# Expert slabs fetched into the inverses' places; GpSimd's addend and mask work moved; channel norm's sums moved forward

## The diff under test

- `KR` and `BG` of the second direction move to other addresses of the arena, and the order in which the experts' slabs take their places changes.
- SyncE issues expert slabs 1 to 4 when the second halves' inverses are read, slab 5 when `y(0, 1)` is full, slabs 6 and 8 to 11 when all of `y` is, 12 to 14 after `mix`. Before, slab 1 and all after it waited for `mix`.
- TensorE forms the channel norm's sum of squares (`cv_var`) ahead of `y(1, 1)`; VectorE takes the mean and centres ahead of the evictions of `sa` and before the taps' place in round 22.
- GpSimd's addend (`group_norm`) waits for the last tap. Its copy of the masks waits for `relu` 1 of the MLP, and the copies of the memory keys and values stand behind it; its edges of `RAW` stand behind the small vectors.
- In the first block's attention, the cuts 17 and 18 (slabs of `fo` and `ao`) stand later on ScalarE and VectorE. In `scalar`, `in_step(0)` gives its cut after the evictions.

```diff
@@ -318,8 +318,8 @@
         RHS = [region(51 + 1.5 * d, 384) for d in range(2)]
         KD = [region(54 + 3 * d, 3, 256) for d in range(2)]
         SA = [region(60 + 1.5 * d, 384) for d in range(2)]
-        KR = [region(106 + 12 * d, 6, 2, 128) for d in range(2)]
-        BG = [region(112 + 12 * d, 6, 2, 128) for d in range(2)]
+        KR = [region(124 - 6 * d, 6, 2, 128) for d in range(2)]
+        BG = [region(112 - 6 * d, 6, 2, 128) for d in range(2)]
         VN = region(130, 2, 384)
         BGN = [region(16 + 3 * d, 2, 384) for d in range(2)]
         ST = [region(22 + 0.75 * d, 3, 64) for d in range(2)]
@@ -403,7 +403,7 @@
         home.insert(PLACE["mk", 0], 0)
         home.insert(PLACE["mv", 0], 1)
         used = [2 + (ND - 2 + i) % NRING for i in range(NRING)]
-        first = [used[0]] + list(range(7, 13)) + [21] + list(range(13, 18)) + used[1:] + [18, 20, 19]
+        first = [used[0], 14, 15, 16, 10, 13, 8, 21, 9, 11, 12, 17, 7] + used[1:] + [18, 20, 19]
         again = [i for i in first if i != 21]
         for j in range(len(EXPERT)):
             home.append(first[j] if j < len(first) else again[(j - len(first)) % len(again)])
@@ -1188,13 +1188,13 @@
                     sa(1, 0)
                     sa(1, 1)
                     y(1, 0)
+                    b = take("cv_var")
+                    pe.wait_ge(*at("cv_sq", 0))
+                    dot(b[:, 0:256], [(ones, CSQ[:, c, :]) for c in range(3)]).then_inc(*fin("cv_var"))
                     y(1, 1)
                 elif i == 23:
                     y_rest(1, 0)
                     y_rest(1, 1)
-                    b = take("cv_var")
-                    pe.wait_ge(*at("cv_sq", 0))
-                    dot(b[:, 0:256], [(ones, CSQ[:, c, :]) for c in range(3)]).then_inc(*fin("cv_var"))
                     out_first()
                 for m in (1, 0):
                     if 24 <= i < 28:
@@ -1429,8 +1429,6 @@
                     s = u // 2
                     if u % 2 == 0 and u:
                         cut(9 + s)
-                    elif u == 15:
-                        cut(17)
                     if u % 2 == 0:
                         copy_out(("g", s), TH[:, 2 * s:2 * s + 2, :], two_blocks(("g", s)), ACT.Tanh, 0.5)
                     elif s % 4 == 3:
@@ -1444,12 +1442,13 @@
                 if 1 <= u <= 16 and (u - 1) % 2:
                     ac.wait_ge(*full(("yf", 1) if u - 1 < 3 else ("o", u - 4)))
                     copy_out(("pt", u - 1), PT[:, (u - 1) % 3, :], bank(("pt", u - 1))[:, :])
-                if u == 16:
-                    cut(18)
+                if u == 15:
+                    cut(17)
             for qt in range(2):
                 ac.wait_ge(*full(("ya", qt)))
                 act(half(YAH[:, :, qt * 128:(qt + 1) * 128]),
                     bank(("ya", qt))[:, :].rearrange("p (c t) -> p c t", c=4), ACT.Copy).then_inc(*mark("ya_act", qt))
+            cut(18)
 
 
             for c in (19, 20, 21):
@@ -1501,13 +1500,18 @@
 
             ac.wait_ge(*eaten(("m2", 15)))
 
-            def in_step(s):
+            def in_cut(s):
                 n = WIN2.index(s)
                 if n == 0:
                     cut(58)
                     cut(59)
                 elif 2 <= n <= 7:
                     cut(58 + n)
+
+            def in_step(s):
+                n = WIN2.index(s)
+                if s:
+                    in_cut(s)
                 key = ("win2", s)
                 ac.wait_ge(*full(key))
                 for j in range(2):
@@ -1597,6 +1601,7 @@
             in_step(9)
             key_rest()
             in_step(0)
+            in_cut(0)
             up(0)
             two(mem_exp, 0)
             in_step(4)
@@ -2293,6 +2298,11 @@
                     dv.wait_ge(*full(key))
                     e.tensor_copy(Y[:, 0, :], bank(key)[:, 0:384]).then_inc(*out_of(key))
                 elif i in (19, 22):
+                    if i == 22:
+                        dv.wait_ge(*full("cv_mean"))
+                        ts(CM, bank("cv_mean")[:, 0:256], 1.0 / 384, None, MUL).then_inc(*out_of("cv_mean"))
+                        dv.wait_ge(*emptied("cv_mean"))
+                        tt(CA, CA, CM.unsqueeze(1).to_broadcast([128, 3, 256]), SUB).then_inc(*mark("cv_dve", "centred"))
                     key = ("sa", i // 22, 0)
                     dv.wait_ge(*full(key))
                     e.tensor_copy(SA[0], bank(key)[:, 0:384]).then_inc(*out_of(key))
@@ -2312,12 +2322,7 @@
                     triangles(1, (i - 10) // 3, (i - 10) % 3)
                 for k in ((0, 1) if i == 0 else (i + 1,) if i < 17 else range(3 * i - 33, min(3 * i - 30, 31))):
                     conv_tap(k)
-                if i == 22:
-                    dv.wait_ge(*full("cv_mean"))
-                    ts(CM, bank("cv_mean")[:, 0:256], 1.0 / 384, None, MUL).then_inc(*out_of("cv_mean"))
-                    dv.wait_ge(*emptied("cv_mean"))
-                    tt(CA, CA, CM.unsqueeze(1).to_broadcast([128, 3, 256]), SUB).then_inc(*mark("cv_dve", "centred"))
-                elif i == 23:
+                if i == 23:
                     mean_eps("cv_var", CR, 1.0 / 384, 1e-5)
                     inverse("cv_var", CR)
                     tt(CA, CA, CR.unsqueeze(1).to_broadcast([128, 3, 256]), MUL).then_inc(*mark("cv_dve", "norm"))
@@ -2507,21 +2512,22 @@
 
 
             po.wait_ge(*loaded["mask"])
+            po.wait_ge(*at("relu", 1))
             e.tensor_copy(maskt, MF).then_inc(*mark("mask_pool", 0))
             po.wait_ge(*emptied("kh"))
             po.wait_ge(*full(("ya", 1)))
             e.tensor_copy(KH2, KH).then_inc(*mark("kv_pool", "k"))
             po.wait_ge(*emptied("vh"))
             e.tensor_copy(VH2, VH).then_inc(*mark("kv_pool", "v"))
-            po.wait_ge(*eaten(("m2", 15)))
-            for edge in (0, 257):
-                e.memset(RAW[:, :, edge:edge + 1], 0.0).then_inc(*mark("edge_pool", 0))
             tt(c0, smu[:, 0, :], smu[:, 1, :], ADD).then_inc(*mark("small_pool", "sum"))
             po.wait_ge(*now("small_pool"))
             ts(c0, c0, -1.0, 1.0, MUL, ADD).then_inc(*mark("small_pool", "c0"))
             ts(hw[:, 0:6], pk("dw0"), 0.5, 0.0, MUL, ADD).then_inc(*mark("small_pool", "dw"))
             ts(hw[:, 6:12], pk("ia0"), 0.5, 0.0, MUL, ADD).then_inc(*mark("small_pool", "hw"))
             ts(omka, pk("ka"), -1.0, 1.0, MUL, ADD).then_inc(*mark("small_pool", "ka"))
+            po.wait_ge(*eaten(("m2", 15)))
+            for edge in (0, 257):
+                e.memset(RAW[:, :, edge:edge + 1], 0.0).then_inc(*mark("edge_pool", 0))
 
 
             def key_decay(d):
@@ -2602,6 +2608,8 @@
             for d in range(2):
                 for h in range(6):
                     e.memset(LQ1[d][h], 0.0).then_inc(*mark("zero_pool", ("lq", 1, d) if h == 5 else ("lq1", d, h)))
+            for c in range(3):
+                po.wait_ge(*at("cv_dve", ("tap", 30, c)))
             for m in (1, 0):
                 group_norm(m)
             po.wait_ge(*at("cv_sq", 1))
@@ -2655,19 +2663,30 @@
 
 
             fetch(ND)
-            sp.wait_ge(*at("cv_pool", "mix"))
-            fetch(ND + 1)
+            for d in range(2):
+                sp.wait_ge(*full(("x", 1, 6, d)))
+                sp.wait_ge(*full(("bgn", d, 1)))
+                for n in range(2):
+                    sp.wait_ge(*emptied(("lq", 1, d, 2, n)))
+            for j in range(1, 5):
+                fetch(ND + j)
+            sp.wait_ge(*full(("y", 0, 1, 0)))
+            fetch(ND + 5)
             sp.wait_ge(*y_full(0, 1))
             sp.wait_ge(*y_full(1, 1))
             sp.wait_ge(*emptied("bonus"))
             for m in range(2):
                 sp.wait_ge(*emptied(("gup", m)))
-            for j in (2, 3, 4, 5, 6, 8, 9, 10, 11, 12):
+            for j in (6, 8, 9, 10, 11):
+                fetch(ND + j)
+            sp.wait_ge(*at("cv_pool", "mix"))
+            fetch(ND + 12)
+            for j in (13, 14):
                 fetch(ND + j)
             for m in range(2):
                 sp.wait_ge(*full(("mix", m)))
             fetch(ND + 7)
-            for j in range(13, 17):
+            for j in (15, 16):
                 fetch(ND + j)
             sp.wait_ge(*eaten(("wo2", 3)))
             sp.wait_ge(*full(("x3", 1, 3)))
```

## The computation

```python
def conformer_conv(pc, conv_w, conv_b, ln_g, ln_b):
    val, gate = jnp.split(pc, 2, axis=-1)
    u = val * jax.nn.sigmoid(gate)
    u = lax.conv_general_dilated(u, conv_w[:, None, :], window_strides=(1,),
        padding=[(CONV_PAD, CONV_PAD)], ..., feature_group_count=CONV_WIDTH) + conv_b
    mu = jnp.mean(uf, axis=-1, keepdims=True)
    var = jnp.mean(jnp.square(uf - mu), axis=-1, keepdims=True)
    uf = (uf - mu) * lax.rsqrt(var + LN_EPS) * ln_g + ln_b
    return jax.nn.silu(uf)

def rwkv7_bidirectional(...):
    ...
    y = ((y - mu) * lax.rsqrt(var + GN_EPS) * lnx_g + lnx_b)
    y = (y + bonuses[0] + bonuses[1]).reshape(B, S, RWKV_WIDTH) * g

def expert_choice_ffn(h, w_router, w_gate, w_up, w_down):
    aff = jax.nn.softmax(h @ w_router, axis=-1)
    gates, idx = lax.top_k(jnp.swapaxes(aff, 1, 2), cap)       # 32 tokens for each of 16 experts
    xe = jax.vmap(lambda hb, ib: hb[ib])(h, idx)
    hid = jax.nn.silu(einsum(xe, w_gate)) * einsum(xe, w_up)   # 1024 x 1024 each, 16 experts
    ye = einsum(hid, w_down) * gates[..., None]
    return jnp.zeros_like(h).at[bidx, idx].add(ye)
```

## Where the time went without the edit

| | before |
|---|---|
| time, median of 3 runs | 1200.1 us (1199.68 to 1200.41) |
| profiled execution, its own time | 1196.62 us |
| profiled execution, its span | 1194.8 us |
| TensorE busy | 998.6 us, 84% of the span |
| VectorE busy | 483.1 us |
| ScalarE busy | 327.2 us |
| GpSimd busy | 101.3 us |
| moved by DMA | 312.62 MB, mean 262 GB/s |

### Profiler output for the unedited kernel

One profiled execution on the slowest core, in us unless ns is written; L12 is line 12 of the kernel. 1 busy time (PEld: TensorE's weight loads), 2 busy tenths in 40 slices (PEclk: granted clock), 3 DMA queues, 4 the chain that ended last, 5 costly groups with the idle time before them and its releaser, 6 DMA issues.

```text
span 1194.8 us, 18043 instructions
## 1 busy us (share of the span) xinstructions
PE 998.6 (84%) x7984; PEld 697.8 (58%) x7984; DVE 483.1 (40%) x739; ACT 327.2 (27%) x512; POOL 101.3 (8%) x118
## 2 busy tenths in 40 slices
PE   5989999989999999999999999966666665666566
PEld 4789777688899999898877878410100111011022
DVE  3583344465666644478889655200000000000012
ACT  2533333333455443365444123100000000000002
POOL 0091200001100000001421310000000000000000
PEclk9999999989899999999999899987777788777879
DMA  9823466734355554533300049999999999999996
GB/s 388 323 80 121 181 254 242 264 121 149 117 189 182 212 177 176 177 133 114 107 4 3 2 171 421 420 422 422 422 420 422 422 422 421 421 422 420 422 421 261
DMA packets 43134, 312.62 MB, mean 262 GB/s; under 512 B 4784, under 2 KB 5040, under 8 KB 5552
## 3 DMA queue, kind: packets, MB, share of 16 engines
q1 hardware_dynamic: 42768, 309.89, 65.0%
q10 hardware_dynamic: 288, 1.57, 0.3%
HBM read 310.40 MB, written 1.05 MB: 261 GB/s over the span
## 4 chain that ended last, share of the span: by engine, by line
PE 53%; DMA 34%; DVE 7%; ACT 3%; issue 2%; POOL 1%; SPq 1%; DVEq 0%; ACTq 0%
PE bank L518 38%; DMA arena<-w_gu 11%; DMA arena<-w_ed 7%; DMA ring<-w_gu 5%; PE bank L534 4%; PE bank L930 3%; PE bank L522 3%; DMA constt<-w_ed 3%; DMA ring<-w_ed 2%; DMA constt<-w_gu 2%; DMA packt<-w_gu 2%; DVE arena L1777 2%; ACT arena L1331 1%; PE bank L702 1%; DVE half L1777 1%
## 5 line engine op out<-in xcount | busy, mean ns | idle before, releaser
L518 PE MATMUL bank<-half 128*128 128x256 f32 x3328 | 418.5, 288 | 11.1 <-DVE half L1777 8.3
L518 PEld LDWEIGHTS bank<-half 128*128 128x128 f32 x3328 | 410.9, 195 | 22.6 <-issue 12.3
L1331 ACT ACTIVATE arena<-bank 128x512 f32<-128x512 f32 (+4 forms) x202 | 95.6, 515 | 575.1 <-PE bank L522 298.6
L534 PE MATMUL bank<-arena 128*32 128x512 f32 x968 | 157.1, 746 | 84.9 <-DMA arena<-w_gu 55.1
L1777 DVE TENSOR_TENSOR half<-ring,half 128x2048 fp32r<-128x2048 f32 x66 | 151.5, 2297 | 116.6 <-ACT half L1331 116.6
L534 PEld LDWEIGHTS bank<-arena 128*32 128x32 f32 x968 | 24.5, 121 | 204.2 <-DMA arena<-w_gu 116.7
L1331 ACT ACTIVATE half<-ring 128x2048 fp32r<-128x2048 f32 x66 | 125.7, 1906 | 52.2 <-PE bank L518 46.0
L534 PE MATMUL bank<-ring,arena 128*32 128x512 f32 x600 | 95.0, 730 | 34.8 <-DMA ring<-w_gu 21.0
L1777 DVE TENSOR_TENSOR arena<-bank,arena 128x256 f32<-128x256 f32 (+2 forms) x72 | 37.6, 524 | 175.4 <-PE bank L518 169.2
L1782 DVE TENSOR_SCALAR arena<-arena 128x256 f32<-128x256 f32 (+1 forms) x21 | 7.3, 356 | 244.8 <-ACT arena L1331 244.8
L518 PE MATMUL bank<-arena 128*128 128x64 f32 (+3 forms) x432 | 75.4, 333 | 10.4 <-ACT arena L1331 6.9
(11 more groups left out here) (154 smaller groups left out, 668.3 us busy)
## 6 DMA issues: line engine op xcount, KB each, us to landing
arena<-w_gu SPq DMA_DIRECT2D x80, 1024.0 KB, 26.7
arena<-w_ed SPq DMA_DIRECT2D x41, 1024.0 KB, 27.5
ring<-w_gu SPq DMA_DIRECT2D x33, 1024.0 KB, 27.0
ring<-w_m SPq DMA_DIRECT2D x32, 1024.0 KB, 4.8
ring<-w_ada SPq DMA_DIRECT2D x24, 1024.0 KB, 6.9
ring<-w_win SPq DMA_DIRECT2D x18, 1024.0 KB, 4.8
ring<-w_ed SPq DMA_DIRECT2D x18, 1024.0 KB, 27.2
ring<-w_gate SPq DMA_DIRECT2D x8, 1024.0 KB, 5.0
```

Source lines behind the costliest of these rows:

```text
L518: x = e.matmul(dst, l, r, start=start and j == 0, stop=stop and j == last)
L534: x = e.matmul(b[32 * q:32 * q + 32, :], left[q], wv[:, q, :], start=(k == 0), stop=(k == 7), tile_position=(0, 32 * q))
L1331: return e.activation(dst, src, func, bias=bias, scale=scale)
```

## Timing with the edit

New time over old: 0.9846, so faster.

The changed kernel takes 1180.97 us (median of 4 runs, 1179.06 to 1181.91), the kernel before 1199.89 us beside it (1196.79 to 1200.41): the ratio is 0.9846, 95% interval 0.9824 to 0.9867. The profiled execution took 1179.06 us, its span is 1177.3 us against 1194.8.

The account below looks back on a forecast made before the run. TensorE's serial chain to the first expert product at 749 us, then gapless expert slabs at 421 GB/s, set the end. Terms 4.0 + 3.0 + 2.05 + 3.0 - 0.6 = 11.5 us gave 1188.5 us, range 1182 to 1196.5.

Parts of the forecast that it names:

- The early slabs: Expert slabs fetched ahead of mix: only 20 places, full before the first expert product either way; worth below 1 us.
- The cuts behind the evictions: Attention's end: TensorE waits behind cuts on ScalarE and VectorE, 5.5 us with those between; moving the cuts gains 4.0 us.
- The masks out of the MLP's start: GpSimd's masks copy stretches VectorE's products; removing it gains about 2 us, plus 1 us of the half clock that follows.
- The convolution's taps on VectorE without GpSimd's addend beside them: Nine taps, 8.31 us beside the addend, end over 4 us sooner alone; TensorE's wait of 2.05 us goes.
- the clock behind it: After TensorE's wait for the taps, clock 0.50 for some 11 us; up to 5.9 us return, half counted, 3.0.
- The channel norm's sum ahead of TensorE's last products of the recurrence: The norm's sum ahead of y(1, 1) moves the last y back by its own 1.5 us; 0.6 us lost.
- The way to slower: Later addend and norm hold mix back, output product's second half at half clock, delayed cuts stall products: 1204 us; slower 0.04.

## Review

### Why the prediction was right or wrong

The direction was right and the size wrong: 1188.5 us was forecast with 1182 as the lower bound, and 1180.97 was measured, 18.9 us faster where 11.5 were summed. The sum took the right waits of TensorE; the step that failed is the price of what follows a wait. Behind the waits at attention's end the half clock stood at nothing (4.0 us summed, 6.70 measured), behind the wait for the taps it was halved (3.0 summed, 4.93 measured), and the norm's sum was taken for a loss (0.6 us) where it gave 1.3.

The main cause of the gain: TensorE, whose chain of dependent work leads to the first expert product, lost pauses behind VectorE, ScalarE and GpSimd, and with them stretches at half clock. With GpSimd's addend alone moved back ahead of VectorE's taps the kernel took 1188.57 us, 7.6 us more. With the cuts and the masks' copy put back it took 1192.34 us, 11.4 us more, of which the trace gives 8.3 to the cuts and 3.0 to the masks. Together that is 19.0 us against 18.9. That it meets so closely is in part chance: the cuts cost 8.3 us there and 6.7 between the kernel before and the changed one, and the norm's 1.3 us aren't in it.

**The early slabs are worth about nothing: right.** The argument was that the expert slabs have 20 places, which are full in time whatever is done, and that the first expert product must free one. With the early fetch alone, the kernel took 0.9995 of the time before (0.9982 to 1.0007), and its DMA moved nothing from 745 to 750 us, ahead of that product. Without it, but with all the rest, it took 1181.47 us, 0.5 us over the changed kernel, which isn't resolved. In that kernel's trace the stream of slabs has no gap from its start at 688 us, while the changed kernel's DMA stands still from 725 us: with a chain shorter still the early slabs would begin to count, but no run shows it.

**The cuts behind the evictions, 4.0 us: the waits right, the clock left out.** At attention's end ScalarE and VectorE cut two slabs ahead of the evictions that TensorE waited for. The two traces show 6.70 us there, from the gates' product ahead of it to the merge behind it. The waits fell by 1.7, 1.4 and 1.2 us, 4.3 in all; the other 2.4 us are the clock, which was 0.58 from 242 to 247 us before and stayed at 1.00. The term had only waits in it, though the clock stood in the same trace. That the 2.4 us are the clock is read from the traces; no run filled these waits.

**The masks out of the MLP's start, 3.0 us: right.** GpSimd's copy of the masks had slowed VectorE's products beside it. It was 3.19 us between the two traces, 2.98 us when put back.

**The convolution's taps on VectorE without GpSimd's addend beside them, wait of 2.05 us: right; the clock behind it, "of which I count half, 3.0": too small.** The wait gave 2.12 us, the clock 4.93. The half was a hedge, not a reading: the trace showed clock 1.00, a wait of 2.05 us, then 0.50 for some 10 us (the prediction has 11) with TensorE busy throughout. In the kernel with the addend back, seven useless products in that pause kept the clock at 1.00 and brought 1188.57 us down to 1182.23. That settles that this pause brought this fall; the stretch took 15.84 to 15.89 us in the three profiles with the pause and 10.96 in the five without it. The Trainium skill, "TensorE: Matmul & The Clock Gate", section "What's actually happening", says that the clock is either 1.2 or 2.4 GHz by how busy the engine has recently been. The filled pause agrees with it: 0.50, the lower level, without the filling, and 1.00, the higher, with it.

**The channel norm's sum ahead of TensorE's last products of the recurrence, "0.6 us lost": wrong in sign.** I took the norm's result, for which TensorE waits 2.16 us in the output product, to come 0.6 us later, as those products come 1.5 us later. I overlooked that VectorE had stood idle for 0.88 us behind the addition of the last of them, waiting for the sum, and that a shorter wait is also cheaper in clock. With the old order put back the output product took 21.5 us from its start (with a wait of 2.16 us), in the new order 19.1 us (1.36 us), and over the whole stretch the new order gains 1.35 us. The time of that kernel, 1180.24 us, can't show it.

**What was in no term:** 0.77 us between the MLP and the last round, and 0.45 us in the expert stream. Neither is shown to be the change's: five profiles of kernels with most of the change took 157.3 to 158.4 us for the first, where the kernel before took 158.1 and the changed one 157.3, and the expert stream took from 433.8 to 435.3 us with 434.5 and 434.1 here. Summed, the trace has 6.70 + 3.19 + 0.77 + 2.12 + 4.93 + 1.33 + 0.45 = 19.5 us against 11.5. Of the 8 us between them 2.7 are the cuts, 1.9 the clock behind the taps' wait and 1.9 the norm. So 4.3 us of the miss is half clock left out or halved.

**The way to slower** had the addend and the norm holding back the norm's result, and the delayed cuts stalling the products that read them. The addend ended at 673.8 us and its next step on GpSimd began at 684.5, so it had over 10 us to spare; and TensorE's waits at the merge behind the cuts, 0.63 and 1.80 us, are the same in both traces.

### What to carry to other kernels

A prefetch into an idle stretch pays only if it brings the first release of a place forward, or, which no run here shows, if the places were not yet full at that release: count the places first. On the chain that sets the end, price a pause of TensorE as the pause and the half-clock stretch that the trace shows behind it, whole. Where GpSimd works beside VectorE's two-input instructions and TensorE waits for VectorE, look at what VectorE's instructions take with and without it (0.92 and 0.40 us a tap here): GpSimd's own row doesn't show that price. And compare a stretch over several profiles before a difference of under 1 us, or of 2 us in the router, is put down to a change.

### What the hardware showed that was not expected

A pause of 2.05 us was followed by half clock for about 10 us (0.50 from 674 to 682 us, 0.86 from 682 to 686) though TensorE was busy in all of it. Pauses of 1.36 or 1.37 us ahead of the output product's second half were followed by none in four profiled kernels (48 products in 10.63 us), and the pause of 2.16 us at the same place was followed by one in all three that had it (12.31 us). What follows a pause also differs from one profile to the next: behind 2.8 us at 67 us of the span, 432 products took 52.10 us in one profile and 53.4 to 53.6 us in seven; and behind the first wait at attention's end, 2.50 us, the clock stayed at 1.00 until 242 us in the kernel before, 5 us and a wait of 1.36 us later, and was 0.50 at once in the one with the cuts and masks put back, which made 6.7 and 8.3 us of the stretch over the changed kernel. The profiled execution of the changed kernel had no wait for the norm's result, but a clock of 0.57 from 679 to 683 us in the first half, behind a pause of 0.94 us that brought no fall in four others; its output product took 19.2 us, as in those with the wait of 1.36 us.

The clock also fell with no such pause ahead of it. In three of the eight profiles the router (the products that choose the experts' tokens) ran at 0.50, with no wait of TensorE over 0.25 us in the 10 us before, and the first expert product came 2 us later for it. Ten of its products in the kernel without the early slabs, then the same ten in the changed kernel:

```profile
716.14 4.61 PE L518 MATMUL bank<-constt 128*128 128x256 f32 x10
```

```profile
715.34 2.40 PE L518 MATMUL bank<-constt 128*128 128x256 f32 x10
```

Why it fell in these three and not in the other five stays open.
